# Two thirds of the first MLP's second matmul in seven products per four blocks, and a factor of the gated network moved to GpSimd

**Trace summary.** How to read it: one execution, slowest core, us unless ns; L and a number is a source line. 1 busy time by engine, 2 the same in 40 slices (tenths; PEclk the granted TensorE clock), 3 DMA queues, 4 the chain that set the end, 5 groups by cost and what they waited for, 6 DMA issues and landing times.

```text
span 2518.2 us, 42475 instructions
## 1 busy us (share of the span) xinstructions
PE 2462.4 (98%) x18132; PEld 2077.6 (83%) x18132; DVE 1551.4 (62%) x2445; ACT 1017.0 (40%) x1563; POOL 240.2 (10%) x224
## 2 busy tenths in 40 slices
PE   8999999999999999999999999999999999999998
PEld 7888888876777887798988889888668987889888
DVE  7865756647846445676755667575345744557558
ACT  4223323327643233545434333344256444333334
POOL 0110101000220000000000110111321000011110
PEclk9999999999999999999999999999999999999999
DMA  8664666622210003354542336345212421335435
GB/s 337 197 194 126 193 192 189 195 92 84 80 47 4 5 27 104 92 147 138 142 136 84 102 103 173 99 113 164 67 47 71 143 88 59 104 104 147 127 97 133
DMA packets 94140, 298.80 MB, mean 119 GB/s; under 512 B 10512, under 2 KB 12816, under 8 KB 93440
## 3 DMA queue, kind: packets, MB, share of 16 engines
q1 hardware_dynamic: 75184, 233.71, 29.2%
q0 software_dynamic: 18768, 62.38, 10.0%
HBM read 291.85 MB, written 4.19 MB: 118 GB/s over the span
## 4 chain that ended last, share of the span: by engine, by line
PE 88%; DVE 6%; ACT 2%; issue 2%; SPq 1%; DMA 1%; POOL 0%; DVEq 0%; ACTq 0%
PE ps L740 21%; PE ps L746 18%; PE ps L744 17%; PE ps L790 4%; PE ps L795 4%; PE ps L793 4%; PE ps L756 3%; PE ps L759 3%; DVE WLs L2014 1%; PE ps L802 1%; PE ps L943 1%; PE ps L956 1%; ACT WHs L1361 1%; SPq L3003 1%; PE ps L908 1%
## 5 line engine op out<-in xcount | busy, mean ns | idle before, releaser
L2014 DVE TENSOR_TENSOR WLs<-raw,WHs 128x1024 fp32r<-128x1024 f32 (+3 forms) x458 | 488.4, 1067 | 279.5 <-ACT WHs L1361 276.9
L740 PE MATMUL ps<-HH,WHs 128*128 128x512 f32 x1728 | 651.9, 400 | 3.7 <-DVE Pq L2700 2.1
L1361 ACT ACTIVATE WHs<-raw 128x1024 fp32r<-128x1024 f32 (+3 forms) x476 | 441.3, 930 | 449.4 <-PE ps L746 227.3
L746 PE MATMUL ps<-HH,WLs 128*128 128x512 f32 x1434 | 559.4, 390 | 2.9 <-DVE WLs L2014 2.9
L744 PE MATMUL ps<-HL,WHs 128*128 128x512 f32 x1434 | 558.5, 389 | 0.0
L740 PEld LDWEIGHTS ps<-HH,WHs 128*128 128x128 f32 x1728 | 325.4, 189 | 76.1 <-issue 11.5
L746 PEld LDWEIGHTS ps<-HH,WLs 128*128 128x128 f32 x1434 | 269.2, 188 | 61.5 <-DVE WLs L2014 4.6
L744 PEld LDWEIGHTS ps<-HL,WHs 128*128 128x128 f32 x1434 | 269.6, 188 | 54.7 <-issue 2.2
L790 PE MATMUL ps<-HT,WHs 128*128 128x256 f32 x952 | 267.4, 281 | 4.4 <-DVE X L2093 3.4
L793 PE MATMUL ps<-HT,WHs 128*128 128x256 f32 x952 | 266.5, 280 | 0.6 <-DVE HT L2274 0.3
L795 PE MATMUL ps<-HT,WLs 128*128 128x256 f32 x952 | 266.1, 280 | 0.0
(11 more groups left out here) (449 smaller groups left out, 3736.9 us busy)
## 6 DMA issues: line engine op xcount, KB each, us to landing
ada<-in_adaw POOLq DMA_DIRECT2D x80, 512.0 KB, 4.7
raw<-in_mw_0b SPq DMA_DIRECT2D x32, 512.0 KB, 3.7
raw<-in_f1gu_b SPq DMA_DIRECT2D x20, 512.0 KB, 3.7
raw<-in_f2gu_b SPq DMA_DIRECT2D x20, 512.0 KB, 3.5
raw<-in_f1gu_a_m SPq DMA_DIRECT2D x18, 512.0 KB, 3.5
raw<-in_w_in_m SPq DMA_DIRECT2D x18, 512.0 KB, 3.5
raw<-in_f2gu_a_m SPq DMA_DIRECT2D x18, 512.0 KB, 3.5
ada<-in_adaw SPq DMA_DIRECT2D x16, 512.0 KB, 16.5
```

Of the source, the lines that this page charges most:

```text
L740: pe.matmul(o[m], WHs[:, s, w], hi, start=k == 0, stop=False)
L746: t = pe.matmul(o[m], WLs[:, s, w], hi, start=False, stop=k == DEPTH_K[name] - 1)
L1361: act.activation(WHs[:, SLOT[v], 0:n], piece(v), ACT.Copy).then_inc(*S.up("w_hi", ("hi", v)))
L2014: dve.tensor_tensor(WLs[:, s, 0:n], piece(v), WHs[:, s, 0:n].bitcast(F32), SUB).then_inc(*S.up("w_lo", ("lo", v)))
```

**Starting point.**

| what | value |
|---|---|
| median of 3 runs | 2515.96 us (2511.45 to 2517.24) |
| profiled execution | 2520.01 us |
| its span | 2518.2 us |
| PE busy | 2462.4 us (98%) |
| DVE busy | 1551.4 us (62%) |
| ACT busy | 1017.0 us (40%) |
| POOL busy | 240.2 us (10%) |
| chain that ended last | PE 88%, DVE 6%, ACT 2%, issue 2% |

**Reference program.**

```python
# first block, layer i (0 and 1): D_FF = 4096
mod = c_act @ ada_w[i] + ada_b[i]          # 6 x 1024 factors, one matrix-vector product
...
h = _modulate(_rmsnorm(x, norm_g[i, 1]), sh2, sc2)
x = x + gt2[:, None, :] * (jnp.square(jax.nn.relu(h @ mlp_w1[i])) @ mlp_w2[i])
...
# second block: D_FF_2 = 2816, used twice
def swiglu(h, w_gate, w_up, w_down):
    return (jax.nn.silu(h @ w_gate) * (h @ w_up)) @ w_down
x = x + 0.5 * swiglu(rmsnorm(x, ffn1_norm[l]), ...)
...
x = x + 0.5 * swiglu(rmsnorm(x, ffn2_norm[l]), ...)
```

**Change tried.** Layer 0's MLP becomes three parts of 10, 10 and 12 hidden blocks; the second matmul of the first two is of kind "s", the third stays plain. All four weight sums of a group are then made on VectorE in that layer. The first matmul's opening group narrows from eight blocks ("e") to four ("g"). The dots of `mod` drop out of the 28 steps of each "s" part except five (steps 3, 10, 17, 24, 26) and out of the last step of the matmul ahead of it, and their buffers go from six to three. In the gated networks, from the fourth block on, GpSimd multiplies the gate product by the norm's factor, so VectorE no longer multiplies the up block by it, and a block is finished at its own step and not at the next one's. In all "s" projections the combination `T4` of the last hidden pair is made after the first draw.

```diff
-NADA = 6
+NADA = 3
...
-        ("mw1_0a", "e", 16, 8), ("mw2_0a", "m", 8, 16), ("mw1_0b", "m", 16, 8), ("mw2_0b", "m", 8, 16),
+        ("mw1_0a", "g", 10, 8), ("mw2_0a", "s", 8, 10), ("mw1_0b", "m", 10, 8), ("mw2_0b", "s", 8, 10),
+        ("mw1_0c", "m", 12, 8), ("mw2_0c", "m", 8, 12),
...
-MLP = ["ab", "abc"]
+MLP = ["abc", "abc"]
...
# TensorE
-                dense("mw1_0a", h, lambda k: ("HL", "m0", k))
-                dense("mw2_0a", hm, lambda k: ("mlo", "mw1_0a", k))
-                dense("mw1_0b", h, lambda k: ("HL", "m0", k))
-                dense("mw2_0b", hm, lambda k: ("mlo", "mw1_0b", k))
+                for part in "ab":
+                    dense("mw1_0" + part, h, lambda k: ("HL", "m0", k))
+                    fast("mw2_0" + part)
+                dense("mw1_0c", h, lambda k: ("HL", "m0", k))
+                dense("mw2_0c", hm, lambda k: ("mlo", "mw1_0c", k))
...
# ScalarE, gated network
                 def evac(m, j0=0):
-                    if m % 2 == 0:
+                    j = j0 + m // 2
+                    if j >= 3 and m % 2:
+                        waiting.append(j)
+                        closing[0] = finish()
+                    if (m % 2 == 0) == (j < 3):
                         return
...
# VectorE, weight sums
-                    if v + 1 < len(WANT) and WANT[v + 1][1] == "s" and WANT[v + 1][3] in (2, 6):
+                    if v + 1 < len(WANT) and WANT[v + 1][1] == "s" and WANT[v + 1][3] in (SUMMED if v < HALT else (2, 6)):
                         sum_quarters(v + 1)
...
+                if i == 1:
...
+                    dve.tensor_tensor(quarter(v0, 1), quarter(v0, 1), quarter(v0, 0), ADD).then_inc(*S.up("w_sum", ("sum", v)))
+                if i == 4:
...
+                    dve.tensor_tensor(quarter(v0, 2), quarter(v0, 2), quarter(v0, 3), ADD).then_inc(*S.up("w_sum", ("sum", v)))
...
# VectorE, the last hidden pair
                 def between(draw):
                     def evac(m):
                         draw(m)
                         if m == (0, 0):
                             low(src, k, 1, t12)
+                            fourth_combination(src, k, odd, t12[:, early], t34[:, late])
...
# VectorE, dots of mod
-                        dense(one, hidden_fast(one), within if part == "a" else after)
-                        dense(two, last_lows(one)(residual(two)), after)
+                        dense(one, hidden_fast(one), before_last(one, within if part == "a" else after))
+                        dense(two, last_lows(one)(residual(two)), (lambda i: after(i) if i in (3, 10, 17, 24, 26) else None) if after else None)
...
# VectorE, gated network
+                    else:
...
+                        on.wait_ge(*S.at("gr", n, j))
+                        dve.tensor_tensor(pr[i], taken(*up), pr[i - 1], MUL).then_inc(*S.up("v_evac", ("h3", n, j), ("free", *up)))
...
+                    if j >= 3 and e == 1:
+                        waiting.append(j)
+                        closing[0] = finish()
+                        return
...
# GpSimd, gated network
                     pool.tensor_tensor(a_, a_, sqt[j % 2], MUL).then_inc(*S.up("g_ffn", ("ga", n, j)))
+                    if j >= 3:
+                        on.wait_ge(*S.at("ga", n, j))
+                        pool.tensor_tensor(a_, a_, rstd, MUL).then_inc(*S.up("g_ffn", ("gr", n, j)))
```

More of the change, by code:

```diff
@@ L72 @@
 SUMMED = (1, 2, 4, 6)
-ADDED = (1, 4)
 def pieces():
@@ L464 @@
 MEMORY = memory_order()
-RESIDUAL = {"cw_out": ("x0", "c", "m0"), "mw2_0a": ("c", "c2", None), "mw2_0b": ("c2", "r", "r"),
+RESIDUAL = {"cw_out": ("x0", "c", "m0"), "mw2_0a": ("c", "c2", None), "mw2_0b": ("c2", "c3", None), "mw2_0c": ("c3", "r", "r"),
             "w_o": ("back", "m", "m1"), "mw2_1a": ("m", "m2", None), "mw2_1b": ("m2", "m3", None), "mw2_1c": ("m3", "fg", "fg"),
@@ L470 @@
             "f2d_a": ("f2", "f2b", None), "f2d_b": ("f2b", "end", "end")}
-GATE = {"cw_out": (0, 2), "mw2_0a": (0, 5), "mw2_0b": (0, 5), "w_o": (1, 2), "mw2_1a": (1, 5), "mw2_1b": (1, 5), "mw2_1c": (1, 5),
+GATE = {"cw_out": (0, 2), "mw2_0a": (0, 5), "mw2_0b": (0, 5), "mw2_0c": (0, 5), "w_o": (1, 2), "mw2_1a": (1, 5), "mw2_1b": (1, 5), "mw2_1c": (1, 5),
         "f1d_a": 0.5, "f1d_b": 0.5, "w_out": 1.0, "wo": 1.0, "f2d_a": 0.5, "f2d_b": 0.5}
@@ L535, in build @@
         wsum = at_("wsum", WK + 119040, [128, 768])
+        HT0 = at_("HT0", WK + 32832, [128, 2, 5, 1792], F32R)
+        wsum0 = at_("wsum0", WK + 104512, [128, 640])
         tmp_ = at_("tmp", WK + 122880, [128, 4, 512])
         cbc = at_("cbc", WK + 131072, [128, 1024])[:, :]
-        ada = at_("ada", WK + 98304, [128, NADA, 1024])
+        ada = at_("ada", WK + 107072, [128, NADA, 1024])
         ada1 = at_("ada1", WK + 32768, [128, 16, 1024])
@@ L652, in minus_gate, with inputs, staged @@
         def minus_gate(name, m):
-            return ngate[:, m:m + 1] if isinstance(GATE[name], tuple) else -GATE[name]
+            if not isinstance(GATE[name], tuple):
+                return -GATE[name]
+            n = 8 * GATE[name][0] + m
+            return ngate[:, n:n + 1]
+        def inputs(src):
+            return HT0 if src[0:5] == "mw1_0" else HT
+        def staged(src):
+            return sqa[:, 2:4] if src[0:5] == "mw1_0" else T2
         def piece(v):
@@ L657, in piece, with loaded @@
             if WANT[v][1] != "s":
-                return loaded(RAW[v], n)
+                return loaded(v, RAW[v], n)
             i = WANT[v][3]
             return wsum2[:, 0:n] if i == 2 else quarter(v, [0, 1, None, 4, 2, 3, 4][i])
-        def loaded(r, n):
-            return wsum[:, 0:n] if PLACE[r] == NRAW else raw_[:, PLACE[r], 0:n]
+        def loaded(v, r, n):
+            if PLACE[r] == NRAW:
+                return (wsum0 if v < HALT else wsum)[:, 0:n]
+            return raw_[:, PLACE[r], 0:n]
         def quarter(v, q):
-            return loaded(RAW[unit_of(v, 0), q], 128 * WANT[v][4])
+            return loaded(v, RAW[unit_of(v, 0), q], 128 * WANT[v][4])
         def gains(name):
@@ L770, in fast @@
                 src = name.replace("mw2", "mw1")
+                HT = inputs(src)
                 for a in range(BLOCKS[name] // 2):
@@ L1487, in high @@
             def high(src, k, g, x):
-                act.activation(HT[:, 0, k, GROUP[g]], x, ACT.Copy).then_inc(*S.up("a_in", ("ch", src, k, g)))
+                act.activation(inputs(src)[:, 0, k, GROUP[g]], x, ACT.Copy).then_inc(*S.up("a_in", ("ch", src, k, g)))
             def high_odd(src, k, t12, t34, odd):
                 on.wait_ge(*S.at("T4", src, k))
-                act.activation(HT[:, 0, k, BOTH], t34, ACT.Copy).then_inc(*S.up("a_in", ("ch", src, k, 2), ("ch", src, k, 3)))
+                act.activation(inputs(src)[:, 0, k, BOTH], t34, ACT.Copy).then_inc(*S.up("a_in", ("ch", src, k, 2), ("ch", src, k, 3)))
                 high(src, k, 1, t12)
@@ L1502, in high_last, with high_end, highs_last, after @@
                 high(src, k, 4, odd)
+            def high_end(src, k, t12, t34, odd):
                 on.wait_ge(*S.at("T4", src, k))
                 high(src, k, 3, t34[:, late])
+            def highs_last(*block):
+                def after(i):
+                    if i == 0:
+                        high_last(*block)
+                    if i == 1:
+                        high_end(*block)
+                return after
             def hidden_fast(name):
+                T = staged(name)
                 def evac(m):
@@ L1518, in evac @@
                     elif m < BLOCKS[name] - 1:
-                        high_odd(name, k, T2[:, 0], T2[:, 1], x)
+                        high_odd(name, k, T[:, 0], T[:, 1], x)
                 return evac
@@ L1523, in last_highs @@
                 m = BLOCKS[name] - 1
-                return lambda i: high_last(name, m // 2, T2[:, 0], T2[:, 1], tmp_[:, m % 4]) if i == 0 else None
+                T = staged(name)
+                return highs_last(name, m // 2, T[:, 0], T[:, 1], tmp_[:, m % 4])
             def mlp(layer):
@@ L1770, in ffn @@
             def ffn(n, tag):
-                waiting = []
+                waiting, closing = [], [None]
                 def finish():
@@ L1788, in finish @@
                         else:
-                            return lambda i: high_last(*odd) if i == 0 else None
+                            return highs_last(*odd)
                 def evac(m, j0=0):
-                    if m % 2 == 0:
+                    j = j0 + m // 2
[3 more added lines that the diff above has]
+                    if (m % 2 == 0) == (j < 3):
                         return
-                    j = j0 + m // 2
                     on.wait_ge(*S.at("pr", n, j, 0))
@@ L1798, in evac @@
                     act.activation(sqt[j % 2], pr[2 * (j % 3)], ACT.Sigmoid).then_inc(*S.up("a_evac", ("sg", n, j)))
+                    if j >= 3:
+                        return
                     waiting.append(j)
-                    if len(waiting) > 1:
```

(64 more changed lines are left out.)

**Forecast.** TensorE was taken to bound the kernel, busy 98% of the span with 88% of the chain of waits. The terms -11.5 + 5 - 2.5 gave -9 us, 2507 us, with 2500 to 2515 us holding it 8 times in 10.

**Effect.** New time over old: 0.998, so close to no change.

The changed kernel takes 2509.5 us (median of 13 executions, 2506.7 to 2515.3) against 2515.96 us: 6.5 us by the medians, and a ratio of 0.998 with a 95% interval of 0.9971 to 0.999. In a second comparison on a chip whose executions of both kernels were longer the ratio was 0.9974 (0.9964 to 0.9984).

The account below looks back on a forecast made before the run.

Parts of the forecast that it names:

- the two large terms of layer 0: Layer 0's two seven-product parts: 11.5 us saved on TensorE by fewer matmul columns, 5 us charged back for VectorE.
- the matmuls saved: Layer 0's two changed parts: each turns 240 plain matmuls (54.0 us) into 420 short ones (48.3 us), 11.5 us for both.
- an opening put at nothing: Layer 0's first matmul: its narrower opening group was claimed to be worth nothing either way.
- the term of the gated networks: Both gated networks: one VectorE multiply less per block and the last block ready sooner, 2.5 us off together.
- The feared case: Layer 0's parts: saturated VectorE gaps half a microsecond every step, 14 us more per part, about 2530 us; slower had chance 0.06.
- What VectorE takes back in layer 0: Layer 0's seven-product parts: dots, last hidden pair and waits on ScalarE between steps cost 2.5 us per part, 5 us in all.
- one row of 1.7 us: First gated network: TensorE's largest wait for VectorE at the seven-product stages' start, read as TensorE hardly waiting there.

**Why the prediction was right.**

The kernel came out 6.5 us faster (2515.96 to 2509.5 us, ratio 0.998 with 0.9971 to 0.999). It was forecast 9 us faster, at 2507 us, with 2500 to 2515 us as the range. The direction held, and so roughly did the two large terms of layer 0. But the matmuls saved were read 1.5 us too large from a biased row, an opening put at nothing cost 1.5 us, and the term of the gated networks came out by luck. The feared case, a part 14 us longer than TensorE needs because VectorE leaves a gap at every step, did not come: a part is 2.7 us longer, all of it in its first group.

**The matmuls saved: forecast 11.5 us, by the starts 10.0 us.** The forecast took the paces from the number of records in a window, 222 in 50 us and 87 in 10 us. A window counts every record that touches it, and a matmul's record is longer (0.39 us for 512 columns, 0.28 us for 256) than the distance to the next one. From start to start the paces are 0.2267 us for 512 columns (133 distances from 449.77 to 479.92 us) and 0.1177 us for 256 (128 from 1104.84 to 1119.91 us), so a part saves 240 x 0.2267 - 420 x 0.1177 = 5.0 us, not 5.7. Five matmuls of a plain stage and of a seven-product stage of the kernel before, from the timeline of TensorE:

```profile
196.00 0.39 PE L744 MATMUL ps<-HM,WHs 128*128 128x512 f32 x1
196.23 0.39 PE L746 MATMUL ps<-HM,WLs 128*128 128x512 f32 x1
...
198.27 0.39 PE L746 MATMUL ps<-HM,WLs 128*128 128x512 f32 x1
...
1114.73 0.28 PE L793 MATMUL ps<-HT,WHs 128*128 128x256 f32 x1
...
1116.50 0.28 PE L793 MATMUL ps<-HT,WHs 128*128 128x256 f32 x1
```

From the first line to the third are 2.27 us for 10 matmuls, from the fourth to the fifth 1.77 us for 15.

**What VectorE takes back in layer 0: forecast 5 us, measured 5.4 us.** In the first trace of the changed kernel a part ran for 52.15 us (51.8 from its first to its last high matmul, and three more distances) against 49.4 at TensorE's pace, twice 2.7 us. The size held; the forecast also counted the last hidden pair, but put the delay down to waits on ScalarE between the steps. VectorE waits for ScalarE only where a part begins (0.6 us in the first, 2.3 us in the second), until the last hidden block is handed over 1.5 us after the start. From there it has the last pair on top of the first group and only 0.2 us of pause, and TensorE waits for its draws; in the later groups TensorE has no wait. With three of four weight sums and the dots of these parts cut to 64 columns, each part lost 1.3 to 1.4 us of the delay and TensorE's waits in both went from 3.1 to 1.6 us. That shows VectorE's load for half of the delay; that the other half is the late last pair is read from the order in the timelines, and no run takes it out. The Trainium skill, in Perfetto Trace Analysis, section Optimizing Scalar/DVE Operations, says that the write-acknowledgement half of a VectorE instruction's fixed time overlaps with the next instruction. The trace agrees: records of 0.82 us start 0.73 us apart. A sum of durations, 11 x 0.82 + 7 x 0.48 = 12.4 us for 11 pieces and sums and 7 draws, would have made a group as long on VectorE as on TensorE before any dot; from start to start it is 10.8 us.

**The narrower opening of layer 0's first matmul: forecast nothing, measured about 1.5 us.** Four blocks end at once there, and the hidden values for seven products hold ScalarE and VectorE longer than plain ones. With the same narrow group and plain second matmuls the opening (from the norm's sums on TensorE to the first matmul of the second stage) took 59.8 us and had no wait behind the norm; with seven products it took 61.3 us at the same granted clock (0.86 around the norm), with waits of 0.4 us for a high part and 0.5 us for a low part.

**Layer 0 together: forecast -6.5 us, measured about -3 us.** -10.0 + 5.4 + 1.5 = -3.1 us. From the norm's sums in front of this MLP to those behind it, four executions with the changed layer 0 took 351.7 to 353.7 us (mean 353.0), two with the old one 355.3 and 356.5 (mean 355.9).

**The gated networks: forecast -2.5 us, measured -2.6 us, as the difference of two larger terms.** That the number fits is luck. The forecast held that TensorE hardly waits there, from one row of 1.7 us, and it had no cost in it. From a network's norm's sums to the next ones, the second to the end, five executions with both networks changed took 358.6 and 361.4 us on average, two with them as before 360.45 and 362.1.

From the first matmul of a network's first down projection on, the changed ones were 7.1 us shorter in both together. TensorE's waits in the down projections came to 4.4 and 4.6 us in the two, and to 0.4 to 1.7 us in the five. VectorE's timeline from the last product before a down projection to the first draw shows why, first before the change, then after:

```profile
1503.70 0.69 DVE L2680 TENSOR_TENSOR T<-ps,sqa 128x512 f32<-128x512 f32 x1 [2.53 <-PE ps L746]
1504.31 0.68 DVE L2653 TENSOR_TENSOR tmp<-tmp 128x512 f32<-128x512 f32 x1
...
1505.81 0.69 DVE L2653 TENSOR_TENSOR T<-T 128x512 f32<-128x512 f32 x1
...
1508.88 0.42 DVE L2093 SCALAR_TENSOR_TENSOR X<-ps,X 128x256 f32<-128x256 f32 x1
```

```profile
1500.16 0.69 DVE L2717 TENSOR_TENSOR T<-ps,T 128x512 f32<-128x512 f32 x1 [1.90 <-PE ps L759]
...
1503.01 0.42 DVE L2137 SCALAR_TENSOR_TENSOR X<-ps,X 128x256 f32<-128x256 f32 x1
```

The first draw came 5.2 us behind the last product and now comes 2.9 us behind it. Of these 2.3 us the finish of the block before the last, now made at its own step, is 1.5 us (1504.31 to 1505.81), the dropped multiply 0.6 us, and the later T4 0.3 us. With finish and multiply as before and only T4 later, the draw came 5.0 us behind and the down projections had their old lengths, so T4 is worth nothing measurable; no run parts the other two.

The openings, from the norm's sums to that first matmul, gave back 4.5 us: the third block is now finished right behind the second, and ScalarE rounds the next weight piece only after that. It sat idle for 1.52 us until VectorE had the third block's product, and made the piece then:

```profile
1410.52 0.42 ACT L1503 ACTIVATE HT<-T 128x256 fp32r<-128x256 f32 x1 [1.52 <-DVE T L2713]
1410.84 1.04 ACT L1376 ACTIVATE WHs<-raw 128x1024 fp32r<-128x1024 f32 x1
```

With that one finish moved a step on, the wait of 1.5 us for the high part was gone, the openings went from 134.4 and 132.5 us to 132.7 and 129.3, and the networks took 356.4 and 359.1 us.

**The main cause of the outcome**: seven products save 10.0 us of matmuls in layer 0, VectorE and the opening give back 7, and the earlier finish in the gated networks, with one multiply less on VectorE, saves 7.1 us of which the openings give back 4.5. The stretches add up to -5.1 us, with layer 1's +0.4; the two ratios to the kernel before say -5.0 and -6.5 us.

What stays open: with either half undone the kernel showed no gain at all (ratios 1.0003 and 1.0004, intervals down to 0.9993), where the stretches give each half about 2.5 us (0.999). All four altered kernels of that comparison, also the one with VectorE relieved and the one with plain second matmuls, stand 3 to 4 us higher against the kernel before than their stretches say, while among each other they differ as the stretches do to within 1 us. That points to one common shift of the comparison rather than to halves worth nothing; its cause is open. The whole change was seen twice.

**What to carry to other kernels.**

Read TensorE's pace from the starts of two matmuls some way apart, not from the records in a window. When a stage is replaced by one with fewer matmuls and more preparation, cost the first group of the stage by itself, for there the leftovers of the stage before and the new preparation meet on one engine. When blocks end together, look at what the engine that feeds weights does next: two evacuations in a row before the next weight piece were most of the 4.5 us that the openings took back here from 7.1 us.

**What the runs showed of the hardware.**

**The granted clock after a norm differs between executions of the same code, and a wait can bring it down too.** From 196 to 208 us it was 0.72 in the first trace of the changed kernel, 0.86 in its second, and 1.00 in the one with the gated networks as before, mixtures of the levels of 1.2 and 2.4 GHz, and the opening behind it took 62.5, 61.3 and 60.6 us. TensorE had waited there for the norm (0.8 and 0.7 us). The last of the three had one more wait of 0.9 us in its opening and was still the shortest. In the second network the same two waits were followed by full clock in one execution of the changed kernel and not in the other:

```profile
2190.00:2200.00 10.00, 8.14 (x34) 6.41 (x35) 5.95 (x9) 3.37 (x5) 3.45 (x2) 1.00 0.37 106
```

```profile
2190.00:2200.00 10.00, 8.00 (x28) 5.83 (x27) 6.88 (x10) 4.62 (x7) 2.48 (x2) 0.83 0.18 53
```

Its opening took 131.0 us in the first and 132.5 in the second. The Trainium skill says in TensorE: Matmul & The Clock Gate, section Part 1: The HAM clock gate, that the number of slow matmuls at a kernel's start varies from run to run of one kernel. These rows show the like within a kernel, behind a wait, and differences of 1 to 2 us such as these may be a part of the 8 to 9 us over which executions of one kernel spread here.

**Of a VectorE subtraction and a GpSimd multiply, the one that starts second is held up.** From 1430 to 1500 us, within the first gated network, VectorE's twelve subtractions of this form took 10% longer after the change (count, then busy us and mean ns):

```profile
L2014 DVE TENSOR_TENSOR WLs<-raw,WHs 128x1024 fp32r<-128x1024 f32 x12 | 14.7, 1224 | 3.2 <-ACT WHs L1361 2.9
```

```profile
L2050 DVE TENSOR_TENSOR WLs<-raw,WHs 128x1024 fp32r<-128x1024 f32 x12 | 16.2, 1348 | 11.8 <-ACT WHs L1376 11.5
```

GpSimd has twice the multiplies there, but the added one is not what VectorE met. One block before the change, then one after:

```profile
1445.01 1.23 DVE L2014 TENSOR_TENSOR WLs<-raw,WHs 128x1024 fp32r<-128x1024 f32 x1 [0.46 <-ACT WHs L1361]
1445.58 1.81 POOL L2964 TENSOR_TENSOR tmp<-tmp,sqa 128x512 f32<-128x512 f32 x1 [8.69 <-ACT sqa L1798]
```

```profile
1433.64 1.29 POOL L3034 TENSOR_TENSOR T<-T,sqa 128x512 f32<-128x512 f32 x1 [4.80 <-ACT sqa L1830]
1434.54 1.47 DVE L2050 TENSOR_TENSOR WLs<-raw,WHs 128x1024 fp32r<-128x1024 f32 x1 [1.65 <-ACT WHs L1376]
1435.01 2.15 POOL L3037 TENSOR_TENSOR T<-T,sqa 128x512 f32<-128x512 f32 x1
```

Before, the subtraction was first: it took 1.23 us, and the multiply 1.81. Now GpSimd's old multiply is first: it takes 1.29 us and the subtraction 1.47, and the added multiply, which starts while the subtraction runs, takes 2.15. Taking 1.23 us for the subtraction and 1.29 for a multiply as undisturbed, each time the second one is longer by the time that the two records overlap (0.66, 0.39 and 1.00 us) less about 0.15 us. The Trainium skill, in SBUF — State Buffer, section SBUF: two separate sides, states that a VectorE instruction with two SBUF inputs and a GpSimd instruction that reads SBUF shut each other out for a whole instruction, whichever starts first; these rows agree. VectorE was not the limit in this stretch.
